# Product tiles of a fast matrix product mixed by accumulating transfers, and layer norms rearranged, in one encoder layer

**Trace summary.** One profiled execution on the slowest core, in us unless ns is written; L12 is line 12 of the kernel. 1 busy time (PEld: TensorE's weight loads), 2 busy tenths in 40 slices (PEclk: granted clock), 3 DMA queues, 4 the chain that ended last, 5 costly groups with the idle time before them and its releaser, 6 DMA issues.

```text
span 1260.0 us, 16287 instructions
## 1 busy us (share of the span) xinstructions
PE 1223.3 (97%) x5995; PEld 1027.2 (82%) x6003; DVE 806.6 (64%) x1120; ACT 514.9 (41%) x800; POOL 165.9 (13%) x178
## 2 busy tenths in 40 slices
PE   8999999999988999999999999999999999999996
PEld 7888888888877788888878878888888888888885
DVE  5374747474986676777764457554847474747497
ACT  5242424242434766476633335442324242424242
POOL 2201010101343100001010030001410101010124
PEclk9999999999998999999999999999999999999998
DMA  9938373747257422212163506213573838383701
GB/s 298 286 86 215 89 211 93 207 99 201 48 153 220 116 74 62 84 51 67 51 217 100 184 20 181 84 51 117 173 179 84 217 83 216 83 216 86 214 17 67
DMA packets 178887, 166.99 MB, mean 133 GB/s; under 512 B 5889, under 2 KB 151313, under 8 KB 177809
## 3 DMA queue, kind: packets, MB, share of 16 engines
q1 hardware_dynamic: 165136, 126.92, 33.1%
q0 software_dynamic: 13488, 39.33, 14.2%
q10 hardware_dynamic: 208, 0.01, 0.0%
HBM read 137.93 MB, written 7.34 MB: 115 GB/s over the span
## 4 chain that ended last, share of the span: by engine, by line
PE 86%; DVE 6%; ACT 3%; POOL 2%; issue 2%; DMA 1%; DVEq 0%; SPq 0%; POOLq 0%; ACTq 0%
PE bank L843 19%; PE bank L844 18%; PE bank L845 18%; PE banks_scores L843 9%; PE banks_scores L844 9%; PE banks_scores L845 9%; DVE ring_lo L1841 2%; PE bank L1186 1%; PE bank L863 1%; DMA raw<-in_ffn_w_gate 1%; PE banks_scores L1155 1%; DMA raw<-in_mem_w_k 1%; PE bank L1206 1%; POOL xb L731 1%; ACT prob L1672 1%
## 5 line engine op out<-in xcount | busy, mean ns | idle before, releaser
L843 PE MATMUL bank<-xT_hi,ring_hi 128*128 128x512 f32 (+1 forms) x728 | 279.2, 384 | 2.4 <-DVE ring_lo L1841 2.1
L845 PE MATMUL bank<-xT_hi,ring_lo 128*128 128x512 f32 (+1 forms) x728 | 276.8, 380 | 0.0
L844 PE MATMUL bank<-xT_lo,ring_hi 128*128 128x512 f32 (+1 forms) x728 | 276.7, 380 | 0.0
L1841 DVE TENSOR_TENSOR ring_lo<-raw,ring_hi 128x1024 fp32r<-128x1024 f32 x175 | 221.0, 1270 | 51.6 <-ACT ring_hi L1420 51.0
L1420 ACT ACTIVATE ring_hi<-raw 128x1024 fp32r<-128x1024 f32 x175 | 183.5, 1057 | 165.1 <-PE bank L845 123.2
L843 PEld LDWEIGHTS bank<-xT_hi,ring_hi 128*128 128x128 f32 x728 | 137.0, 188 | 27.7 <-issue 3.0
L845 PEld LDWEIGHTS bank<-xT_hi,ring_lo 128*128 128x128 f32 x728 | 136.9, 188 | 26.4
L844 PEld LDWEIGHTS bank<-xT_lo,ring_hi 128*128 128x128 f32 x728 | 137.1, 188 | 24.4
L843 PE MATMUL banks_scores<-xT_hi,ring_hi 128*128 128x512 f32 (+1 forms) x384 | 142.8, 372 | 0.0
L845 PE MATMUL banks_scores<-xT_hi,ring_lo 128*128 128x512 f32 (+1 forms) x384 | 142.6, 371 | 0.0
L844 PE MATMUL banks_scores<-xT_lo,ring_hi 128*128 128x512 f32 (+1 forms) x384 | 142.6, 371 | 0.0
(11 more groups left out here) (347 smaller groups left out, 2128.1 us busy)
## 6 DMA issues: line engine op xcount, KB each, us to landing
raw<-in_ffn_w_gate SPq DMA_DIRECT2D x44, 512.0 KB, 6.6
raw<-in_ffn_w_up SPq DMA_DIRECT2D x44, 512.0 KB, 6.6
wd<-in_ffn_w_down SPq DMA_DIRECT2D x20, 1024.0 KB, 5.4
raw<-in_mix_w_in SPq DMA_DIRECT2D x34, 512.0 KB, 3.8
t<-in_ffn_w_down SPq DMA_DIRECT2D x20, 512.0 KB, 6.9
t<-wd POOLq DMA_DIRECT2D x10, 512.0 KB, 5.2
wd<-wd POOLq DMA_DIRECT2D x10, 512.0 KB, 8.0
t<-t POOLq DMA_DIRECT2D x10, 512.0 KB, 9.8
```

The source lines that it names most:

```text
L843: pe.matmul(dst, hi, mhi, start=start, stop=False)
L844: pe.matmul(dst, hi, mlo, start=False, stop=False)
L845: return pe.matmul(dst, lo, mhi, start=False, stop=stop)
L1841: nc.vector.tensor_tensor(dst, src, hi.bitcast(F32), ALU.subtract).then_inc(done, 1)
```

**Starting point.**

| | before |
|---|---|
| time, median of 3 runs | 1264.9 us (1261.58 to 1267.56) |
| the profiled execution's own time | 1261.79 us |
| its span | 1260.0 us |
| TensorE busy | 1223.3 us (97%) |
| VectorE / ScalarE / GpSimd busy | 806.6 / 514.9 / 165.9 us |
| norm one, 380 to 385 us: TensorE busy | 0.47 of 5.00 us |
| norm one, 385 to 388 us: granted TensorE clock | 0.50 |
| 1256 to 1260 us: granted TensorE clock | 0.50 |
| 1248 to 1260 us: TensorE busy | 0 of 12 us |
| chain that ended last | TensorE 86%, VectorE 6%, ScalarE 3%, GpSimd 2% |
| accumulating transfers of the loop, issue to landing | 5.2 to 9.8 us (medians by kind) |

**Reference program.**

```python
x = layer_norm(ALPHA * x + 0.5 * swiglu(x, ffn1_w_gate, ffn1_w_up, ffn1_w_down), ln1_g, ln1_b)
x = layer_norm(ALPHA * x + hybrid_mixer(x, ...), ln2_g, ln2_b)
x = layer_norm(ALPHA * x + memory_cross_attention(x, mem, ...), ln3_g, ln3_b)
x = layer_norm(ALPHA * x + 0.5 * swiglu(x, ffn2_w_gate, ffn2_w_up, ffn2_w_down), ln4_g, ln4_b)

def swiglu(x, w_gate, w_up, w_down):            # D_FF = 2816
    return (jax.nn.silu(x @ w_gate) * (x @ w_up)) @ w_down

def layer_norm(x, g, b):
    mu = jnp.mean(x, axis=-1, keepdims=True)
    var = jnp.mean(jnp.square(x - mu), axis=-1, keepdims=True)
    return (x - mu) * lax.rsqrt(var + LN_EPS) * g + b
```

**Modification.**

- In both feed-forward stages the partial sums are mixed by six accumulating transfers (GpSimd issues them, the DMA engines add) and two subtractions on VectorE (`mix_p6`, `mix_c21`) instead of four GpSimd and four VectorE operations. The last quad takes its products in another order (`LAST_ORDER`), and one weight sum of that quad is issued later.
- In `last_down` six banks take tiles at once, in place of four.
- Norms two and three (and blocks 2 and 3 of norm one) become two VectorE instructions a block: (x - mean) * gain, then * inverse deviation + bias. ScalarE's scale and shift and GpSimd's bias addition fall away there. Norm four keeps its operations, in another order around the end tiles.
- Around norm one the splits of the next weights, the transposes' low parts and the norm's blocks stand in another order, and the transposes of norm one rotate over four banks in place of two.

```diff
...
@@ -117,6 +116,7 @@
 LOOP_GATES = (0, 4, 8, 13)
 LOOP_PRODUCTS = (2, 3, 6, 7, 10, 11, 12)
 LAST_PRODUCTS = ((2, 3, 4, 5, 6, 7, 8), (2, 3, 4, 5, 6, 9, 12))
+LAST_ORDER = (0, 3, 4, 5, 1, 2, 6)
 LAST_GATE = (9, 7)
 LAST_DOWN = (11, 10)
 
@@ -131,6 +131,11 @@
 
 def product_unit(f, d, q):
     return quad_unit(f, d, (LOOP_PRODUCTS if d < QUADS - 1 else LAST_PRODUCTS[f])[q])
+
+
+def block_of(d, p):
+
+    return p if d < QUADS - 1 else LAST_ORDER[p]
 
 
 def raw_units(f):
...
@@ -490,6 +498,10 @@
 
             return count if i is None else i * step + count
 
+        def last_bank(j):
+
+            return bank((4, 5, 6, 7, 2, 3, 4, 5)[j])
+
         def raw_at(n):
 
             return raw_3[:, :] if RAW_SLOT[n] == RAW else raw[:, RAW_SLOT[n], :]
...
                     landed_or_made(sum_made[0])
                     pool.dma_start(t_2[:, :, :], t_1[:, :, :], accum_op=ALU.add).then_inc(sum_made[1], 16)
-                    pool.wait_ge(unit_lo, product_unit(f, d, 1) + 1)
+                else:
...
+                p1, p5, p6, p7 = (partial[f][:, k, :, :] for k in range(4))
+                c0, c1 = slice(0, HALF), slice(HALF, D)
+                pool.wait_ge(sums, last + 2)
+                pool.dma_start(x[:, 0:2, c0], p1, accum_op=ALU.add).then_inc(c11_mixed, 16)
+                weight_sums(f, QUADS - 1, 1)
+                pool.wait_ge(mixed, 2 * f + 1)
+                pool.dma_start(p5, p6, accum_op=ALU.add).then_inc(p5_mixed, 16)
+                pool.wait_ge(sums, last + 8)
+                pool.wait_ge(p5_mixed, done)
+                pool.dma_start(p6, p7, accum_op=ALU.add).then_inc(p6_mixed, 16)
+                pool.dma_start(x[:, 2:4, c1], p5, accum_op=ALU.add).then_inc(c22_mixed, 16)
+                pool.wait_ge(sums, last + 12)
+                pool.dma_start(x[:, 0:2, c1], p5, accum_op=ALU.add).then_inc(c12_mixed, 16)
+                pool.wait_ge(c22_mixed, 2 * done - 16)
+                pool.dma_start(x[:, 2:4, c1], p7, accum_op=ALU.add).then_inc(c22_mixed, 16)
+
+            def down_weights(f, x):
+
                 for d in range(QUADS):
-                    group(d)
-
-            def mix_products(f):
-
-                e, last = partial[f], sums_base(f) + 14 * (QUADS - 1)
-                pool.wait_ge(sums, last + 10)
-                nc.gpsimd.tensor_tensor(e[:, 2, :, :], e[:, 2, :, :], e[:, 0, :, :], ALU.subtract).then_inc(acc_mixed, 1)
-                pool.wait_ge(acc_mixed, 4 * f + 1)
-                pool.wait_ge(tiles_mixed, 4 * f + 1)
-                nc.gpsimd.tensor_tensor(e[:, 0, :, :], e[:, 2, :, :], e[:, 1, :, :], ALU.add).then_inc(acc_mixed, 1)
-                pool.wait_ge(sums, last + 12)
-                nc.gpsimd.tensor_tensor(e[:, 3, :, :], e[:, 3, :, :], e[:, 2, :, :], ALU.add).then_inc(acc_mixed, 1)
-                pool.wait_ge(acc_mixed, 4 * f + 3)
-                nc.gpsimd.tensor_tensor(e[:, 1, :, :], e[:, 1, :, :], e[:, 3, :, :], ALU.add).then_inc(acc_mixed, 1)
+                    weight_sums(f, d, 0)
+                    if d < QUADS - 1:
+                        weight_sums(f, d, 1)
+                mix_by_transfer(f, x)
 
             def clear_acc(f):
                 nc.gpsimd.memset(partial[f][:, :, :, :], 0.0).then_inc(acc_zero, 1)
@@ -717,9 +744,14 @@
                 count, col = n * TB + b + 1, slice(b, b + 1)
                 pool.wait_ge(mean_done, count)
                 nc.gpsimd.tensor_scalar(veps[:, col], mv[:, b, 1:2], LN_EPS, None, ALU.add).then_inc(eps_added, 1)
-                nc.gpsimd.tensor_scalar(neg_mean[:, col], mv[:, b, 0:1], -1.0, None, ALU.mult).then_inc(eps_added, 1)
-                pool.wait_ge(eps_added, 2 * count)
+                pool.wait_ge(eps_added, count)
                 nc.gpsimd.tensor_tensor(rstd[:, col], veps[:, col], expo[:, :], ALU.pow).then_inc(rstd_done, 1)
+
+            def make_shift(n, b):
+
+                count, col = n * TB + b + 1, slice(b, b + 1)
+                nc.gpsimd.tensor_scalar(neg_mean[:, col], mv[:, b, 0:1], -1.0, None, ALU.mult).then_inc(negated, 1)
+                pool.wait_ge(negated, shift_use(n, b))
                 pool.wait_ge(rstd_done, count)
                 nc.gpsimd.tensor_tensor(shift[:, col], neg_mean[:, col], rstd[:, col], ALU.mult).then_inc(shift_done, 1)
 
@@ -727,16 +759,14 @@
 
                 if b == 0:
                     pool.wait_ge(gains_in, 32 * (n + 1))
-                pool.wait_ge(gained, n * TB + b + 1)
-                nc.gpsimd.tensor_tensor(x[:, b, :], x[:, b, :], ln_b[:, :], ALU.add).then_inc(ln_done, 1)
-
-            def layer_norm(n, x, lag):
-
-                for b in range(TB + lag):
-                    if b < TB:
-                        inverse_deviation(n, b)
-                    if 0 <= b - lag < POOL_BLOCKS[n]:
-                        add_bias(n, x, b - lag)
+                pool.wait_ge(gained, 2 * b + 1 if n == 0 else n * TB + b + 1)
+                nc.gpsimd.tensor_tensor(x[:, b, :], x[:, b, :], ln_b[:, :], ALU.add)\
+                    .then_inc(block_done[b] if n == 0 else ln_done, 1)
+
+            def layer_norm(n):
+
+                for b in range(TB):
+                    inverse_deviation(n, b)
 
             step(nc.gpsimd.memset(ident[:, :], 0.0))
             nc.gpsimd.affine_select(out=ident[:, :], in_=ident[:, :], compare_op=ALU.not_equal, fill=1.0, base=0,
@@ -772,19 +802,22 @@
             for e, half in enumerate((memT_hi, memT_lo)):
                 pool.dma_start(memT_spill[e], half[:, :, :].rearrange("p k m -> p (k m)")).then_inc(memT_spilled, 16)
             clear_acc(0)
-            weight_sums(0)
-            mix_products(0)
+            down_weights(0, xa)
             pool.wait_ge(memT_spilled, 32)
             pool.wait_ge(unit_used, product_unit(0, QUADS - 1, 6) + 1)
             memT_again()
             pool.wait_ge(unit_lo, U_MK)
-            pool.wait_ge(acc_mixed, 4)
             for e in range(2):
                 _, other = rows_of(e)
                 step(nc.gpsimd.memset(k_low[other, e, :].bitcast(F32), 0.0))
-            layer_norm(0, xa, 1)
+            for b in range(2):
+                inverse_deviation(0, b)
+                make_shift(0, b)
+            for b in range(2):
+                add_bias(0, xa, b)
+                inverse_deviation(0, 2 + b)
             for b in range(TB):
-                pool.wait_ge(ln_done, b + 1)
+                pool.wait_ge(block_done[b], 1)
                 pool.dma_start(x_spill[b * P:(b + 1) * P, :], xa[:, b, :]).then_inc(spilled, 16)
             for o in (O_MK + KC - 2, O_MK + KC - 1):
                 proj_is_out(pool, o)
...
@@ -985,16 +1018,19 @@
                     for m in range(2):
                         ready(n + m)
                         pe.wait_ge(end_lo_done, 1 + m)
-                        for j in range(4):
+                        for j in range(6):
                             if m == 0:
-                                pe.wait_ge(sums, last + (13, 14, 11, 12)[j])
-                            mm = down_product(n, j, m)
+                                if j < 4:
+                                    pe.wait_ge(sums, last + (13, 14, 11, 12)[j])
+                                else:
+                                    pe.wait_ge(h_full, chunk0 + 22)
+                            mm = down_product(n, j, m, last_bank(j))
                             if m == 1:
                                 mm.then_inc(down_full, 1)
-                    for j in range(4, 8):
-                        pe.wait_ge(sums, last + 14 + j - 3)
+                    for j in (6, 7):
+                        pe.wait_ge(sums, last + 14 + j - 5)
                         for m in range(2):
-                            mm = down_product(n, j, m)
+                            mm = down_product(n, j, m, last_bank(j))
                         mm.then_inc(*((down_full, 1) if j < 7 else (unit_used, 2)))
 
                 def closing(n, chunk):
...
@@ -1025,11 +1061,11 @@
                     last_product = product_unit(1, QUADS - 1, 6)
                     ready(last_product)
                     for bb in range(2):
-                        pe.wait_ge(end_sums, 2 * bb + 1)
+                        pe.wait_ge(end_sums, bb + 1)
                         tile_of(last_product, 6, bb, bank(4 + 2 * bb), True, False)
                     pe.wait_ge(end_lo_done, 5)
                     for j in range(4, 8):
-                        pe.wait_ge(end_sums, j - 3)
+                        pe.wait_ge(end_sums, (1, 3, 2, 4)[j - 4])
                         end_tile(j, j % 2 == 1)
 
                 chunk0 = 2 * FF_PAIRS * f
...
@@ -1116,7 +1152,9 @@
                 project(U_MK + m, bank((O_MK + m) % 2)[:, 0:MEM], (memT_hi, memT_lo), MEM)
                 if m in AFTER_MK:
                     b = AFTER_MK.index(m)
-                    pe.wait_ge(ln_done, b + 1)
+                    pe.wait_ge(block_done[b], 1)
+                    if b < 2:
```

(188 more changed lines are left out.)

121 lines of the change are left out of this document (63 added, 58 removed).

**Estimate beforehand.** It took the kernel to be bound by TensorE, busy 97% of the span. Norm one and mixing 6, norms two and three 2, tail 2 us: 10 us, so 1264.9 - 10 = 1255 us, range 1246 to 1264.

**After the run.** The edit hardly moved the run time (-0.49%).

| | before | after |
|---|---|---|
| time, median of 20 runs each | 1262.8 us (1261.6 to 1267.6) | 1253.7 us (1252.0 to 1264.7) |
| mean of the same 20 | 1263.3 us | 1257.2 us |
| ratio after / before | | 0.9951, 95% interval 0.9930 to 0.9973 |
| the profiled execution's own time, span | 1261.79, 1260.0 us | 1262.18, 1260.4 us |
| TensorE busy | 1223.3 us | 1225.6 us |

The change makes the kernel faster, but its times fall into two groups: 11 of 20 lie between 1252.0 and 1253.7 us (short executions), 9 between 1261.6 and 1264.7 us (long ones), and nothing between. So the median (9.2 us less) depends on which group has one more; the ratio and the means (some 6 us less) are the fairer figures. The 20 runs of the kernel before have a median of 1262.8 us, 2.1 us under that of the three runs the forecast started from. The profile after is one of a long execution.

The account below looks back on a forecast made before the run.

Parts of the forecast that it names:

- this part 2 us: Norms two and three: shorter waits, the longest 2.5 us; two instructions a block should win 2 us in all.
- the largest wait: Norms two and three: TensorE's longest wait there, 2.5 us behind the bias addition on VectorE.
- one of 6 us: Norm one and mixing: 6 of some 10 us back, from waits of 5.0 and 2.6 us and clock loss estimated at 2.
- The step behind it: Mixing: GpSimd's additions slow VectorE, 3.43 us against 1.22 us for the same addition; transfers take this work off both engines.
- the ring's loads become the next wait: Norm one: loads into the weights' landing places become the next wait, so only 6 of some 10 us come back.
- The tail was given 2 us: After TensorE's last matmul, some 12 us: VectorE drops one mixing addition and the slowed ones; 2 us expected.
- The prediction saw that one: Tail: gain and bias of blocks 0 and 1 remain, with GpSimd's 6.54 us still in the way.
- The rival it named, transfers that land late: Added transfers, up to 9.8 us and partly chained, land after VectorE wants them; about 1270 us; chance of slower 0.07.
- late sums at norm four and at norm one's last products: Rival's places: norm four's statistics and the first tiles of norm one's last products would wait some 5 us each.
- Its price of 1270 us: Whole kernel, rival's time: about 1270 us, from late transfers and new gaps lowering the clock; chance of slower 0.07.

**Why the prediction was right on the sum and wrong on its parts.**

**The main cause of the measured gain is norms two and three.** Put alone into the kernel before, the two-instruction norms took 1257.8 us against 1263.6 us of before in the same comparison, ratio 0.9957 (0.9944 to 0.9971); the whole change has 0.9951 (0.9930 to 0.9973). Block 1 of norm two took 8.4 us from its mean to its finished values when it passed over GpSimd, ScalarE, VectorE and GpSimd, and takes 3.6 us with two VectorE instructions and one inverse deviation between them. TensorE's waits from 720 to 930 us fell from 4.9 us in total to 0.4 us, with these norms alone as with the whole change.

**The prediction gave this part 2 us: the term was mis-sized.** It named the largest wait (2.5 us behind the last block's bias) and took most of that. Of all waits of the stretch, 4.9 us, 4.5 went, and with the norms alone the time was 5.9 us less in the medians. VectorE works in order and one slow block holds everything behind it, the low parts of the next weights above all; the waits for those (1.7 us) went too.

**That the sum came out near is in part luck.** The forecast was 10 us less than 1264.9 us, so 1255. Twenty runs of the kernel before have 1262.8 us, and the changed kernel is 9.2 us faster in the medians but only 6.1 us in the means. Its runs fall into two groups, short executions (1252.6 us in the mean, 17 of 32) and long ones (1262.8 us, 15 of 32), and none of the 32 took between 1253.8 and 1261.5 us, where the forecast lies. A term of 2 us that measured 5.9 made up for one of 6 us that came in half of the executions only.

**It gave norm one and the mixing 6 us of some 10: right in the short executions, wrong in the long ones.** The step behind it held: GpSimd's additions slow VectorE (3.43 against 1.22 us for one operation), and with GpSimd additions put back in place of the transfers the kernel took 1261.9 us, some 9 us more than the short executions. TensorE's waits of 5.0 us (for low parts of weights) and 2.6 us (for the first sums behind the mixing) did vanish. Against the norms alone, the rest of the change is worth -5 us in the short executions (1252.6 against 1257.8 us) and +5 us in the long ones (1262.8 us). Part of that rest is a loss by itself: the new orders with GpSimd additions are 3 to 4 us slower than the norms alone. The prediction's sentence that the ring's loads become the next wait was the right one, but it took that as a mere limit on the gain, and not as a loss that comes in half of the executions.

The Trainium skill's GPSIMD Engine Reference, section Specifications, says that GpSimd shares its way into SBUF with VectorE and that they contend when VectorE's instruction has two inputs in SBUF. The traces agree: 3.43 us for an addition of two SBUF tensors beside GpSimd, while one with an input in PSUM took 0.68 us beside it, as otherwise.

**About half of the difference between long and short goes with a load beside the transfers.** In the long execution a load of weights for the k projection (the product of the memory with w_k that runs around norm one) was issued at 344.01 us, 0.5 us behind the third of three accumulating transfers, and landed after 11.2 us; in the short one it was issued 0.3 us ahead of the third and took 6.5 us. With the transfers cut to 8 of 512 columns it took 4.4 us, with GpSimd additions 3.7 to 3.9 us, and with two transfers held back 6.4 us. ScalarE and VectorE work in order, so the load held the last hidden part of the feed-forward stage behind it: ScalarE stood idle for it, VectorE's next low part had to wait for ScalarE, and only then came the hidden part (lines from the timelines of ScalarE, VectorE and TensorE):

```profile
355.28 1.06 ACT L1458 ACTIVATE ring_hi<-raw 128x1024 fp32r<-128x1024 f32 x1 [6.35 <-DMA raw<-in_mem_w_k]
356.38 1.23 DVE L1871 TENSOR_TENSOR ring_lo<-raw,ring_hi 128x1024 fp32r<-128x1024 f32 x1 [8.93 <-ACT ring_hi L1458]
...
359.44 0.69 DVE L1954 SCALAR_TENSOR_TENSOR hf<-hf,banks_scores 128x512 f32<-128x512 f32 x1
360.18 0.79 PE L876 MATMUL banks_scores<-ring_hi,end_hi 128*128 128x512 f32 x1 [3.73 <-DVE hf L1954]
```

TensorE waited 3.7 us, then ran at half clock. From 344 to 348 us in the long execution the DMA engines were full (share 1.04) and moved 176 GB/s; full with loads and the memT reload (the transposed memory, which the k projection reads), before, they moved 417 and 307 GB/s (352 to 356 and 356 to 360 us, shares 1.08 and 1.12). Bytes added in SBUF were dear in DMA time here.

Two more traces have the late load: with the store of the projected k moved, and with the memT reload issued later, it was issued 0.5 to 0.6 us behind the third transfer and took 11.2 and 11.1 us. In all four the load is issued 19.0 us behind the stage's first mixing transfer; the third of the three transfers stands at 18.4 to 18.5 us in the three with the late load, and at 19.3 us in the short execution. That these 0.8 us decide which execution becomes long is argued from these four traces; no run moved the load or the transfer by that much alone. The Trainium skill's page DMA: Bandwidth & Descriptors, section Queues, rings and completion order, says that a DMA engine alternates between the queues that have work for it, packet by packet. The traces fit a load that has to share; they don't show the order of service.

**The other half is TensorE ahead of its supplies, and it was there before the change.** Around norm one TensorE projects k in short matmuls of 256 columns and then reaches the forget gate, whose values pass over ScalarE and VectorE before TensorE can use the last of them, called fe. In the changed kernels, where TensorE began the k projection 12.0 us or more ahead of the statistics of block 3, it stood idle at fe for 3.9 to 6.8 us; where it was 9.4 us or less, it didn't. The last column runs on to the forget gate's running sum (its high part subtracted, the "step at fz"); memT later means that its reload was issued only with the first tile of norm one's block 0:

| kernel | k projection begins to block 3's statistics | wait at fe | block 3's statistics to the step at fz |
|---|---|---|---|
| changed, long | 12.0 us | 5.0 us | 44.1 us |
| transfers cut to 8 of 512 columns | 12.3 us | 5.5 us | 44.5 us |
| GpSimd additions in place of the transfers | 12.5 us | 6.3 us | 44.8 us |
| two transfers held back | 13.8 us | 6.8 us | 46.7 us |
| store of the projected k moved | 12.0 us | 3.9 us | 43.6 us |
| transfers one by one | 13.3 us | 6.5 us | 45.5 us |
| changed, short | 9.4 us | none | 38.7 us |
| transfers cut, memT later | 9.3 us | none | 38.7 us |
| whole, memT later | 7.0 us | none | 42.0 us |

The test is the pair with cut transfers: one added wait of 3.0 us for memT brought the time from 1256.8 down to 1249.2 us. The same wait in the whole kernel also took the wait at fe away, but cost 5.6 us at memT and left three of twelve runs at 1264 us, so that its mean (1258.9 us) is no better than that of the changed kernel (1257.2 and 1257.7 us). In the trace of the long execution the link is ScalarE's order: it waited 4.8 us for one load ahead of its copy of a bank of projected k, TensorE waited 0.9 us for that bank, block 3's transposes came late, VectorE made three low parts in a row, and three loads went out within 2.3 us; the second of them landed after 8.7 us, and ScalarE waited 4.9 us for it ahead of the forget gate's first step. ScalarE's two waits:

```profile
395.61 1.06 ACT L1458 ACTIVATE ring_hi<-raw 128x1024 fp32r<-128x1024 f32 x1 [4.75 <-DMA raw<-in_mix_w_in]
...
409.84 1.06 ACT L1458 ACTIVATE ring_hi<-raw 128x1024 fp32r<-128x1024 f32 x1 [4.86 <-DMA raw<-in_mix_w_in]
```

Each link is read from one trace and none was tried alone. Before the change this stretch took 44.5 us as well (11.3 us from the start of the k projection to block 3's statistics), with its wait of 5.0 us in front of the transposes and only 0.3 us at fe. So the changed orders moved that wait, and of the unedited changed kernel only a short execution is rid of it.

**The tail was given 2 us and gave 0.2 to 0.3.** From norm three's last statistics to the end the norms alone need 360.7 us and the whole change 360.4 us. VectorE was freed of the slowed operations as forecast (3.42 and 2.88 us before for a low part, none of that length after), but it then waited 1.35 us for a transfer, TensorE's one wait there stayed (1.5 us before, 1.6 us after), and GpSimd's bias of two blocks, 6.54 us before and after, still stands ahead of the inverse deviation that the last blocks need. The prediction saw that one and didn't draw the conclusion.

**The rival it named, transfers that land late, was real in another place.** It expected late sums at norm four and at norm one's last products. The one at norm four cost 1.35 us of VectorE's time; at norm one it was the loads beside the transfers that came late. Its price of 1270 us was too high.

**What to carry to other kernels.**

- A chain that passes one block over three engines costs more than its largest visible wait where the engine in the middle works in order: count all waits of the stretch.
- Moving adds from an engine to accumulating transfers is no free move. Ask which load is in flight in that window and who waits for it in order.
- If a kernel has two groups of times, compare a trace of each by events that both have; where the difference falls apart in two halves, look for two causes.
- An added wait can be worth more than it costs when TensorE runs ahead into a chain that little covers: it brought 7.6 us with the transfers cut. It brought nothing in the whole kernel, where what it waited for came later.

**What the runs showed of the hardware.**

- An accumulating transfer of 512 KB within SBUF took 4.6 to 5.9 us from issue to landing alone or as the first of three, and 8.2 to 12.1 us as the second or third or beside the memT reload; the DMA engines were full at 176 to 210 GB/s.
- GpSimd's operation on one element per partition (the variance plus a constant, veps) took 0.22 to 0.23 us alone and 1.32 us when VectorE ran its 128x1024 operation with two SBUF inputs at the same time: the contention works both ways.
- The granted clock was 0.50 for about 6.8 us around the end of each of the waits of 5.0 and 5.5 us at fe, beginning some 2 us before TensorE started again (long execution: 414.0 to 420.8 us). Behind the wait of 2.6 us for a partial sum it stayed at 1.00 in the long execution; in the short one it fell behind the same wait, of 2.7 us (mean 0.79 from 337 to 342 us). So the length of a short wait alone didn't tell whether the clock fell.
